# A separate instruction order for the first seven block steps, with FF1 starting at step 7 instead of 8

**Profile.** One profiled execution on the slowest core, in us unless ns is written; L12 is line 12 of the kernel. 1 busy time (PEld: TensorE's weight loads), 2 busy tenths in 40 slices (PEclk: granted clock), 3 DMA queues, 4 the chain that ended last, 5 costly groups with the idle time before them and its releaser, 6 DMA issues.

```text
span 2701.1 us, 48924 instructions; the slowest of 8 cores (2683.1 to 2701.1 us)
## 1 busy us (share of the span) xinstructions
PE 2574.6 (95%) x15788; PEld 1264.8 (47%) x15788; DVE 1326.3 (49%) x2471; ACT 1120.7 (41%) x2019; POOL 716.1 (27%) x939
## 2 busy tenths in 40 slices
PE   3668999999999999999999998899999999999998
PEld 2334555545555555555554543344444444444443
DVE  4665777776777777767666662112222222212222
ACT  3545666666566666666666554440000000000000
POOL 1222222222222222222222111114433333444433
PEclk8778999999999999999999999899999999999999
DMA  8754454554554554545444437883343434444341
GB/s 249 213 128 112 123 129 118 137 126 119 127 136 120 131 131 118 130 118 128 127 118 127 125 113 174 132 185 139 140 162 145 149 152 156 156 156 156 141 161 73
DMA packets 275146, 376.76 MB, mean 139 GB/s; under 512 B 140624, under 2 KB 206160, under 8 KB 265808
## 3 DMA queue, kind: packets, MB, share of 16 engines
q1 hardware_dynamic: 235184, 239.67, 29.2%
q0 software_dynamic: 23184, 42.22, 10.7%
q10 hardware_dynamic: 16528, 91.76, 9.2%
HBM read 216.54 MB, written 150.99 MB: 136 GB/s over the span
## 4 chain that ended last, share of the span: by engine, by line
PE 92%; DMA 2%; issue 2%; DVE 1%; ACT 1%; SPq 1%; POOL 0%; DVEq 0%; ACTq 0%; POOLq 0%
PE psum L545 33%; PE psum L485 32%; PE psum L470 8%; PE psum L390 4%; PE psum L399 4%; PE psum L365 4%; PE psum L412 2%; PE psum L422 2%; PE psum L378 1%; PE psum L380 1%; DMA hsc<-hst 1%; DMA wsf<-ws_s 1%; PE psum L435 1%; SPq L1082 1%; DVE sS L732 0%
## 5 line engine op out<-in xcount | busy, mean ns | idle before, releaser
L485 PE MATMUL psum<-x1T,w1q 128*128 128x512 bf16 x4096 | 940.3, 381 | 18.3 <-ACT rl L566 18.3
L545 PE MATMUL psum<-w2c,hT 128*128 128x512 bf16 x4096 | 884.2, 379 | 1.2 <-ACT rl L566 1.2
L545 PEld LDWEIGHTS psum<-w2c,hT 128*128 128x128 bf16 x4096 | 400.7, 98 | 484.7 <-issue 1.7
L485 PEld LDWEIGHTS psum<-x1T,w1q 128*128 128x128 bf16 x4096 | 381.7, 98 | 461.9 <-issue 52.4
L962 POOL TENSOR_SCALAR stats<-stats 128x1 f32<-128x1 f32 x320 | 84.8, 265 | 1514.9 <-ACT sgu_n L664 460.8
L566 ACT ACTIVATE rl<-psum 128x512 f32<-128x512 f32 x512 | 300.6, 591 | 393.7 <-PE psum L485 387.0
L699 ACT ACTIVATE x1r<-x1r,stats 128x1024 f32<-128x1024 f32 x62 | 77.1, 1243 | 785.0 <-DVE stats L931 785.0
L921 DVE SCALAR_TENSOR_TENSOR x1r<-psum,x1r 128x512 f32<-128x512 f32 x124 | 79.9, 686 | 592.6 <-PE psum L545 592.6
L586 ACT ACTIVATE pT<-sS 128x512 bf16<-128x512 f32 x380 | 230.9, 623 | 170.8 <-DVE sS L732 165.7
L732 DVE SCALAR_TENSOR_TENSOR sS<-psum,biasT 128x512 f32<-128x512 f32 x380 | 253.0, 680 | 99.0 <-PE psum L412 96.9
L470 PE MATMUL psum<-w_out_bf,mixT 128*128 128x512 bf16 x1024 | 254.3, 393 | 16.2 <-ACT mixT L654 16.2
(11 more groups left out here) (97 smaller groups left out, 1897.3 us busy)
## 6 DMA issues: line engine op xcount, KB each, us to landing
hsc<-hst SPq DMA_DIRECT2D x232, 256.0 KB, 2.2
hT<-hsc ACTq DMA_DIRECT2D x58, 1024.0 KB, 6.1
ybuf<-x SPq DMA_DIRECT2D x64, 512.0 KB, 3.7
x1s<-ybuf SPq DMA_DIRECT2D x64, 512.0 KB, 2.7
out<-x1r SPq DMA_DIRECT2D x31, 1024.0 KB, 3.9
x1r<-x1s ACTq DMA_DIRECT2D x29, 1024.0 KB, 5.2
xT<-xt POOLq DMA_DIRECT2D x64, 256.0 KB, 4.2
x1h<-ybuf POOLq DMA_DIRECT2D x64, 256.0 KB, 3.5
```

The costliest lines, as they stand in the source:

```text
L485: ins = e.matmul(psH[u % 2], lhsT=w1q[fc // 4][:, c, (fc % 4) * 128:(fc % 4 + 1) * 128], rhs=x1T[j % 2][:, c, :], start=(c == 0), stop=(c ...
L545: ins = e.matmul(psY[i % 2][s][z], lhsT=hT[i % 3][fc // 16][:, fc % 16, s * 128:(s + 1) * 128], rhs=w2c[fc // 4][:, fc % 4, z * 512:(z + 1 ...
```

**Starting point.**

| | us |
|---|---|
| median of 3 runs | 2698.5 (2698.21 to 2704.45) |
| the profiled execution's own time | 2702.7 |
| its span on the slowest core | 2701.1 |
| spans of the 8 cores | 2683.1 to 2701.1 |
| TensorE (PE) busy | 2574.6 (95%) |
| VectorE (DVE) busy | 1326.3 (49%) |
| ScalarE (ACT) busy | 1120.7 (41%) |
| GpSimd (POOL) busy | 716.1 (27%) |

**Task.**

```python
proj = x @ w_in                              # 1024 -> q 512 | k 128 | v 128 | u 512 | vg 512
attn = windowed attention(q, k, v, sink)     # 128-blocks, keys of the block before, itself, the next; ALiBi, sink logit
sgu  = gelu(u) * (w_s @ LN(gelu(vg)) + b_s)  # spatial mixing inside each 128-position chunk, 8 groups
mix  = concat(RMSNorm(attn), RMSNorm(sgu)) @ w_out
x    = LN1(alpha * x + mix)
x    = LN2(alpha * x + relu(x @ w_ff1)**2 @ w_ff2)   # 1024 -> 4096 -> 1024
```

**Patch.** Constants: FF1's units begin at step `TE` = 7 with seven units a step for 48 steps (before: from step 8, for 40 steps), so that as many units as before, 432, lie inside the steps. For steps 0 to 6 all five queues get a loop of their own, cut below; the bodies of the helpers (`queries`, `gelus`, `gate_norm`, `ln1_scale`, ...) are the operations that stood in the loop before, with the same waits. Block t-2 gets both halves of its mix and its LN1 within step t, where the second half and LN1 stood in step t+1, and `scores(t, 1)` moves from step t+1 to the end of step t. Steps 7 and later keep the order of before.

```diff
-T0 = 8
-THIN = 40
+TE = 7
+THIN = 48
 ...
+        for t in range(TE):                      # tensor
+            for ic in range(4):
+                q_part(t, ic)
+            kv(t)
+            if t >= 2:
+                mix_transpose(t - 2)
+            gu(t)
+            if t >= 1:
+                scores(t - 1, 2)
+            gv(t)
+            if t >= 2:
+                mix(t - 2, 0)
+                mix(t - 2, 1)
+            if t >= 1:
+                values(t - 1, 0)
+            scores(t, 0)
+            if t >= 1:
+                values(t - 1, 1)
+            spatial(t)
+            scores(t, 1)
 ...
+        for t in range(TE):                      # scalar
+            queries(t)
+            keys_values(t)
+            if t >= 2:
+                mix_copy(t - 2)
+            if t >= 1:
                 expo(t - 1, 2, 0)
                 expo(t - 1, 2, 1)
+            gelus(t)
+            expo(t, 0, 0)
+            expo(t, 0, 1)
+            if t >= 1:
+                attn_squares(t - 1)
+            expo(t, 1, 0)
+            gate_squares(t)
+            expo(t, 1, 1)
 ...                                              # w_out casts in step 1, w1_cast of the step's group
+        for t in range(TE):                      # vector
+            m = t - 2
 ...
+            if t >= 1:
                 biased(t - 1, 2, 0)
                 biased(t - 1, 2, 1)
+            if t >= 2:
+                mix_add(m, 0)
+            gate_stats(t)
+            if t >= 2:
+                mix_add(m, 1)
+            if t >= 1:
                 attn_den(t - 1, 0)
                 attn_rec(t - 1, 0)
+            gate_norm(t)
+            if t >= 1:
                 attn_out(t - 1, 0)
+            biased(t, 0, 0)
+            if t >= 1:
                 attn_den(t - 1, 1)
                 attn_rec(t - 1, 1)
                 attn_out(t - 1, 1)
+            biased(t, 0, 1)
+            gate_gain(t)
+            if t >= 2:
+                ln1_stats(m, 0)
+            gate_bias(t)
+            if t >= 2:
+                ln1_stats(m, 1)
+            gate(t)
+            biased(t, 1, 0)
+            biased(t, 1, 1)
+            if t >= 1:
+                attn_scale(t - 1)
+            if t >= 2:
+                ln1_mean(m)
+                ln1_centre(m)
+            gate_scale(t)
+            if t >= 2:
+                ln1_scale(m)
 ...                                              # casts of w_out and w_ff1 as before
+        for t in range(TE):                      # gpsimd
+            gate_root(t)
+            x_load(t + 3)
+            if t >= 1:
+                attn_rms(t - 1)
+            gate_rms(t)
+            if t >= 2:
+                ln1_root(t - 2)
+                x1_half(t - 2)
+            for k in w1_group.get(t, ()):
+                w1_cast(k)
 ...
+        for k in range(3):                       # sync
+            y_load(k)
+        for k in range(6):
+            w1_load(k)
+        for t in range(TE):
+            if t >= 3:
+                x1_turn(t - 3)
+                y_load(t)
+            for k in w1_group.get(t, ()):
+                if k + 6 < 32:
+                    w1_load(k + 6)
+            if t >= 2:
+                x1_store(t - 2)
```

More of the change, by code:

```diff
@@ L168, in build_nc @@
     hT = [None, None, None]
-    hT[0] = M.tiles("hT0", BF16, [16, 256], 2)
+    hT[0] = M.tiles("hTE", BF16, [16, 256], 2)
     HX = M.off
@@ L250, in build_nc @@
     u0 = 0
-    for t in range(T0, STEPS):
+    for t in range(TE, STEPS):
         for s in range(8):
-            if u0 < NU and not (s == 0 and t < T0 + THIN):
+            if u0 < NU and not (s == 0 and t < TE + THIN):
                 unit_of[t, s] = u0
@@ L487, in unit @@
             ins.then_inc(f_mm, 1)
-        for t in range(STEPS):
+        for t in range(TE):
[18 more added lines that the diff above has]
+            scores(t, 1)
+        for t in range(TE, STEPS):
             if t < NB:
@@ L496, in tensor @@
             unit(unit_of.get((t, 1)))
-            if t >= 3:
+            if t > TE:
                 mix(t - 3, 1)
-            if 1 <= t <= NB:
+            if TE < t <= NB:
                 scores(t - 1, 1)
@@ L604, in scalar, with queries @@
                 e.activation(out=esink, in_=esink, func=AF.Exp).then_inc(esink_a, 1)
-        for t in range(STEPS):
-            u = [unit_of.get((t, s)) for s in range(8)]
[L608 to L612, removed]
+        def queries(t):
+            e.wait_ge(q_mm, t + 1)
+            if t >= 2:
+                e.wait_ge(s_mm, n_s(t - 2, 2))
+            e.activation(out=qz[t % 2], in_=psA, func=AF.Copy).then_inc(qz_a, 1)
@@ new lines, in keys_values, with gelus @@
+        def keys_values(t):
+            e.wait_ge(kv_mm, t + 1)
+            e.activation(out=kT[t % 5], in_=psB[:, 0:128], func=AF.Copy).then_inc(k_ev, 1)
+            if t == 0:
+                e.wait_ge(c_dve, 3)
+            e.activation(out=vaug[:, t % 6, :, 0:64], in_=psB[:, 128:256].rearrange("p (g d) -> p g d", g=2),
+                         func=AF.Copy).then_inc(v_ev, 1)
+        def gelus(t):
+            warm(AF.Gelu, 2 * t + 2)
+            e.wait_ge(gv_mm, t + 1)
+            if t >= 1:
+                e.wait_ge(sg3_d, t)
+            e.activation(out=gu_sb, in_=psA, func=AF.Gelu).then_inc(gelu_u, 1)
+            if t >= 1:
+                e.wait_ge(vn_d, t)
+            e.activation(out=gv_sb, in_=psB, func=AF.Gelu).then_inc(gelu_v, 1)
+            warm(AF.Exp, 2 * t + 3)
@@ new lines, in mix_copy, with gate_squares @@
+        def mix_copy(m):
+            e.wait_ge(tr_mm, m + 1)
+            if m >= 2:
+                e.wait_ge(mix_mm, 2 * (m - 2) + 2)
+            e.activation(out=mixT[m % 2], in_=psT, func=AF.Copy).then_inc(mixcp_a, 1)
+        def gate_squares(t):
+            e.wait_ge(sg3_d, t + 1)
+            if 4 <= t < NPE + 4:
+                e.wait_ge(tr_mm, t - 3)
+            elif t >= NPE + 4:
+                e.wait_ge(mixT_in[2 * (t % 2) + 1], 16 * ((t - 4 - NPE) // 2 + 1))
+            e.activation(out=sgu_n[t % 4], in_=sgu_f, func=AF.Square, accum_out=ssq_s[t % 2]).then_inc(sqs_a, 1)
@@ new lines, in attn_squares @@
+        def attn_squares(m):
+            e.wait_ge(attn_d, 2 * m + 2)
+            if 2 <= m < NPE + 2:
+                e.wait_ge(tr_mm, m - 1)
+            elif m >= NPE + 2:
+                e.wait_ge(mixT_in[2 * (m % 2)], 16 * ((m - 2 - NPE) // 2 + 1))
+            e.activation(out=attn_n[m % 2], in_=attn_f, func=AF.Square, accum_out=ssq_a[m % 2]).then_inc(sqa_a, 1)
+        for t in range(TE):
[4 more added lines that the diff above has]
+            if t >= 1:
+                expo(t - 1, 2, 0)
+                expo(t - 1, 2, 1)
+            gelus(t)
[6 more added lines that the diff above has]
+            expo(t, 1, 1)
+            if t == 1:
+                e.wait_ge(small_in, 80)
+                for c in range(0, 8, 2):
+                    e.wait_ge(wo_in[c], 16)
+                    e.activation(out=w_out_bf[:, c, :], in_=wo_st[c], func=AF.Copy,
+                                 scale=gcol[:, c:c + 1]).then_inc(wo_act, 1)
+            for k in w1_group.get(t, ()):
+                w1_cast(k)
@@ L613, in scalar @@
+        for t in range(TE, STEPS):
+            u = [unit_of.get((t, s)) for s in range(8)]
             relu(u[0])
@@ L621, in scalar @@
             if t < NB:
[L622 to L628, removed]
+                keys_values(t)
+            if TE < t <= NB:
                 expo(t - 1, 1, 1)
             if t < NB:
[L631 to L640, removed]
+                gelus(t)
+            if t <= NB:
                 expo(t - 1, 2, 0)
@@ L648, in scalar @@
             square(u[4])
[L649 to L654, removed]
+            if t < NPE + 2:
+                mix_copy(t - 2)
             relu(u[5])
@@ L808, in vector @@
         e.wait_ge(lb_d, 8)
[L810 to L846, removed]
@@ new lines, in ln1_stats, with ln1_mean, ln1_centre @@
+        def ln1_stats(m, hf):
+            e.wait_ge(madd_d, 2 * m + hf + 1)
+            e.bn_stats(out=st12[m % 2][:, hf * 6:hf * 6 + 6], in_=ybuf[m % 3][:, hf * 512:(hf + 1) * 512]).then_inc(bn1_d, 1)
+        def ln1_mean(m):
+            e.wait_ge(bn1_d, 2 * m + 2)
+            e.bn_aggr(out=mv1[m % 2], in_=st12[m % 2]).then_inc(mv1_d, 1)
+        def ln1_centre(m):
+            y = ybuf[m % 3]
+            if m == 0:
+                e.wait_ge(ln1_in, 32)
+            e.wait_ge(mv1_d, m + 1)
+            e.scalar_tensor_tensor(out=y, in0=y, scalar=mv1[m % 2][:, 0:1], in1=G1, op0=ALU.subtract,
+                                   op1=ALU.mult).then_inc(y1_d, 1)
@@ new lines, in ln1_scale, with gate_stats, gate_norm @@
+        def ln1_scale(m):
+            y = ybuf[m % 3]
+            e.wait_ge(y1_d, m + 1)
+            e.wait_ge(r1, m + 1)
+            e.scalar_tensor_tensor(out=y, in0=y, scalar=rstd1[m % 2], in1=B1, op0=ALU.mult, op1=ALU.add).then_inc(y2_d, 1)
+        def gate_stats(t):
```

(201 more changed lines are left out.)

**Effect.** Run time went up by 0.51%.

The changed kernel took 2714.27 and 2715.09 us against 2698.2 to 2704.5 us before: a ratio of 1.0051, 95% interval 1.0027 to 1.0075, that is 14 us (7 to 20) slower.

What follows compares the result with a forecast made beforehand. Before FF1 a serial loop of hand-overs sets each step, no engine being full; from FF1 on TensorE sets the time. 9 us gained, about 10 lost in steps, 4 at FF1's start: 5 us slower, 2703 us, range 2680 to 2716.

Steps and rivals of the forecast that it cites:

- The load waits: Steps before FF1: 5 us waits for slots used twice within a group stay; the last, before step 7's first ReLUs, costs 3 to 5 us.
- The new loop of steps 0 to 6: Serial hand-overs in the early steps: a step takes 25.5 to 30 us against 25; five steps lose about 10 us.
- TensorE's clock in the new loop: Early steps: the chain before the casts counted as about 22 us with TensorE at full clock, 27 at the slow one.
- Dropping step 7 from the starved stretch: Step 7, before FF1: some 18 us long with about 12 us of full-speed TensorE work; gives back 8 to 9 us.
- The strongest way to the other side: Early steps: denser TensorE keeps its clock up, steps take 22 to 23 us, time about 2682 us; faster by over 0.3%: 0.31.

**Why the prediction was wrong.**

**The main cause.** The change lost 14 us, and 12 of them are one load. FF1's first unit needs x1 of blocks 0 to 3, transposed. The transposing load of block 3 stands on the sync queue behind the loads of `w_ff1` pieces 30 and 31, and these wait for casts at the end of step 6. With FF1 at step 8 that delay was hidden: 15 us lay between the issue of the load and its need. With FF1 at step 7 TensorE waits 15 to 17 us for it on every core. With those two loads issued behind the transpose, and nothing else altered, the changed kernel went back to 1.0007 of the time before (0.9971 to 1.0042), and step 8 began 12.6 us earlier on the median core. In the old order of the steps, with FF1 at step 7, the same exchange was worth 11 us (1.0030 to 0.9989).

**The load waits were to stay, and the last one to cost 3 to 5 us at the start of FF1: this step failed.** The prediction did see that a load into a slot used twice within its group waits for a cast. It followed that wait to the engines that cast and need the piece, and not along the queue that issues: there it held everything behind it for 20 us, which the trace before already showed as one row of 19.65 us on the sync queue. The start of FF1 cost 12 us instead of 4; the 8 us between are most of the way from the forecast of 2703 to the measured 2714. That 2714 still lies below 2716, the upper end of the range, is luck: no term of the prediction stood for this hold.

**The new loop of steps 0 to 6 was to lose about 10 us: right in sum, wrong in where.** With the new order alone and FF1 left at step 8 the kernel was 8 us slower (1.0031, 1.0018 to 1.0045). But the prediction had each of five steps grow from 25 to between 25.5 and 30 us. (Its own terms, 22 or 27 us and three casts of 1.05, give 25.2 to 30.2 us for a step and 1 to 26 us lost in five steps, not 3 to 20; the 10 was a choice within a wide range.) From cast to cast the steps 3 to 5 took 24.2 to 25.6 us at the median of the eight cores, against 24.5 to 24.7 before. Most of the lag came by the first cast of step 1 (4.7 us; the casts of `w_out` then stand behind a longer chain), up to the casts of step 2 (2.5 more) and up to those of step 6 (2.3 more). Which operation in the new lists makes that lag was read from the traces only, and no run isolated it.

**TensorE's clock in the new loop, which the prediction left open between full and slow: it moved and did not rise as a whole.** Between 130 and 165 us the median granted clock of the eight cores was 0.90, against 0.74 before; between 95 and 130 it was 0.80 against 0.82, and between 165 and 200 it was 0.80 in both. The mix gained (379 to 464 ns a matmul between 130 and 200 us, against 497 to 541), and the u projection lost (461 to 628 ns, against 379 to 477). The u projection comes right after TensorE's new wait for ScalarE: 14.4 us in that stretch on the profiled core, against 3.1 before.

**Dropping step 7 from the starved stretch was to give 8 to 9 us: about 7.** The prediction took the step as 18 us long, about the time from the last cast to the first unit. From query projection to query projection it was 27.2 us before, and 28.1 with the new order and FF1 at step 8. With the new order, seven units in it (12.1 us of work) and the load in time it was 32.6. So 12.1 us of work went in for 4.5, a gain of 7.6. By time these two kernels, which differ in where FF1 begins and in the place of the two held loads, lie 6.5 us apart (1.0031 and 1.0007); their intervals overlap, so by time alone this gain is not clear of noise.

**The sum.** Forecast: 9 gained, 10 lost, 4 lost, 5 us slower. Measured: 6.5 gained, 8 lost, 12 lost, which makes 14 (the three are differences of the same ratios, so they must add up). The strongest way to the other side, a denser TensorE that shortens each step from 25 to 22 or 23 us, did not come (five such steps would have gained 10 to 15 us, not the 10 to 12 of the prediction). The one kernel that was faster than before, by 3 us, kept the old order, began FF1 at step 7 and issued the transposing load ahead of the two loads.

**What to carry to other kernels.**

When a consumer is moved earlier, list for each of its inputs the instruction that issues the load, and read what stands in front of it on that queue: a load that waits for a buffer holds all later loads of its queue, needed or not. A wait in the trace that costs nothing today (here 20 us on a DMA queue, with 15 us left between the issue of the load behind it and its need) is the price of tomorrow's earlier start. Put loads in the order of need, the ones that wait for a slot last.

**What the runs showed of the hardware that was not expected.**

- A step in which TensorE mostly waits takes in extra matmuls for under half their length: in the same order of steps, 12.1 us of FF1 in step 7 made it 4.5 us longer (28.1 to 32.6 us, median cores).
- The granted clock of one stretch differs from core to core though all run the same program: from 130 to 165 us it was 0.80 to 0.95 on the eight cores of the changed kernel, and 0.69 to 0.95 with the transpose issued first, in the same order of steps. A reading of the clock from one core of one execution would have made it a rise from 0.74 to 0.95.
- The 20 us hold on the sync queue is nearly the same in the kernel before and in the old order with FF1 at step 7 (rows of 19.65 and 19.63 us), and 21.63 us after the change. With the two waiting loads moved behind it, the transposing load was issued at 185.0 us instead of 212.9.
